# A softmax branch's low-key product on 64 rows, two heads side by side in TensorE

### What does this kernel compute?

```
def diff_attention(q, k, v, lam):
    # q, k: (B, H, 2, S, d) with H = 4, S = 512, d = 64
    scale = d ** -0.5
    def block(qblk):
        s = jnp.einsum('bhtqd,bhtkd->bhtqk', qblk, k) * scale
        p = jax.nn.softmax(s, axis=-1)
        w = p[:, :, 0] - lam * p[:, :, 1]
        return jnp.einsum('bhqk,bhke->bhqe', w, v)
...
def hybrid_layer(x, layer, ...):
    h = rms_norm(x, norm_g)
    proj = jnp.einsum('bsd,dc->bsc', h, w_in)
    ...
    qb = apply_rope(b_q ...); kb = apply_rope(b_k ...)
    o_b = diff_attention(qb, kb, vb, lam)
    ...
    return x + jnp.einsum('bsd,de->bse', mixed, w_out)
```

### Which lines change?

The low query is still written to the other head's rows, but VectorE now writes the low keys into the head's own rows, with one subtraction for the query and one for the keys in place of one for both. The DMA copies of the second mixer's low keys are gone, and `scores(0)` waits for `b_parts` (VectorE's low parts) and for the two copies of high keys alone. For `scores(0)` to `scores(3)` the order of matmuls is now: both heads' products with the high keys over 128 rows, then both heads' products with the low keys over the own 64 rows, rows 0 to 63 for one head and 64 to 127 for the other. The product of low query and low key is no longer computed for this mixer. The third mixer's scores keep their form.

```diff
-        copied = [sig(f"copied{n}", 4 * 16) for n in range(2)]
+        copied = [sig("copied0", 2 * 16), sig("copied1", 4 * 16)]
...
+        def low_query(eng, t, n, head):
+            own, other = rows_of(head), rows_of(1 - head)
+            return eng.tensor_tensor(yh[other, q_of(n, head), :], t[own, 0, :], yh[own, q_of(n, head), :].bitcast(F32), ALU.subtract)
+
+        def low_key(eng, t, n, head):
+            own = rows_of(head)
+            return eng.tensor_tensor(yh[own, low_of(n, head), :], t[own, 1, :], yh[own, high_of(n, head), :].bitcast(F32), ALU.subtract)
...
-                    def copy_low(n):
-                        act.wait_ge(*(b_parts, c_parts)[n].at(G, 1))
+                    def copy_low():
+                        act.wait_ge(*c_parts.at(G, 1))
                         for head in range(2):
-                            copy_rows(n, low_of, head, 1 - head)
+                            copy_rows(1, low_of, head, 1 - head)
...
                     swap_halves("ck")
-                    copy_low(0)
...
                         if u == 1:
-                            copy_low(1)
+                            copy_low()
...
                         dve.wait_ge(*qk_high.at(G, head + 1))
-                        ins = low_parts(dve, w, 0, head)
+                        low_query(dve, w, 0, head)
+                        ins = low_key(dve, w, 0, head)
...
                         if p == 0:
-                            pe.wait_ge(*copied[0].at(G, 64))
+                            pe.wait_ge(*copied[0].at(G, 32))
+                            pe.wait_ge(*b_parts.at(G, 1))
                             pe.wait_ge(*att_ready.at(G, 1))
...
-                        n = p // 4
+                        if p < 4:
+                            q = slice(P * p, P * p + P)
+                            for head in range(2):
+                                pe.matmul(score[head][:, :], yh[:, q_of(0, head), q], yh[:, high_of(0, head), :], start=True, stop=False)
+                            for head in range(2):
+                                own = rows_of(head)
+                                pe.matmul(score[head][:, :], yh[own, q_of(0, head), q], yh[own, low_of(0, head), :], start=False, stop=True).then_inc(score_done.sem, 1)
+                            return
                         for half in range(2):
...
```

More of the change, by code:

```diff
@@ L1403, in scores @@
                             pe.wait_ge(*copied[1].at(G, 64))
-                        n = p // 4
+                        if p < 4:
[6 more added lines that the diff above has]
+                            return
                         for half in range(2):
-                            head, b = (half, p) if n == 0 else ((p - 4) // 2, 2 * (p % 2) + half)
+                            head, b = (p - 4) // 2, 2 * (p % 2) + half
                             q = slice(P * b, P * b + P)
-                            pe.matmul(score[half][:, :], yh[:, q_of(n, head), q], yh[:, high_of(n, head), :], start=True, stop=False)
-                            pe.matmul(score[half][:, :], yh[:, q_of(n, head), q], yh[:, low_of(n, head), :], start=False, stop=True).then_inc(score_done.sem, 1)
+                            pe.matmul(score[half][:, :], yh[:, q_of(1, head), q], yh[:, high_of(1, head), :], start=True, stop=False)
+                            pe.matmul(score[half][:, :], yh[:, q_of(1, head), q], yh[:, low_of(1, head), :], start=False, stop=True).then_inc(score_done.sem, 1)
                     def turn_weights(u):
```

### What did one profiled run look like?

How to read it: one execution, slowest core, us unless ns; L and a number is a source line. 1 busy time by engine, 2 the same in 40 slices (tenths; PEclk the granted TensorE clock), 3 DMA queues, 4 the chain that set the end, 5 groups by cost and what they waited for, 6 DMA issues and landing times.

```text
span 1221.3 us, 17501 instructions
## 1 busy us (share of the span) xinstructions
PE 1200.3 (98%) x5764; PEld 975.9 (80%) x5764; DVE 704.6 (58%) x1077; ACT 442.7 (36%) x800; POOL 832.1 (68%) x598
## 2 busy tenths in 40 slices
PE   7999999999999999999999999999999999999997
PEld 5877888788878887687888778887888798777886
DVE  6776327632753375677658842584257435648753
ACT  6425523542454236100253463245314532450011
POOL 5787377738772976677849863875498548857881
PEclk9999999999999999999999999999999999999999
DMA  7333633453354336474244362526252715366622
GB/s 244 102 108 119 174 104 104 130 148 120 94 148 121 120 103 164 164 257 155 91 150 140 97 173 84 157 76 187 74 162 86 191 52 155 103 173 224 219 72 69
DMA packets 119950, 165.39 MB, mean 135 GB/s; under 512 B 73696, under 2 KB 77280, under 8 KB 119520
## 3 DMA queue, kind: packets, MB, share of 16 engines
q1 hardware_dynamic: 96960, 119.83, 31.5%
q10 hardware_dynamic: 22944, 44.98, 12.3%
HBM read 122.83 MB, written 25.17 MB: 121 GB/s over the span
## 4 chain that ended last, share of the span: by engine, by line
PE 92%; DVE 4%; issue 1%; ACTq 1%; DMA 1%; ACT 1%; POOLq 0%; POOL 0%; DVEq 0%
PE proj L1252 53%; PE proj L1356 10%; PE turn L1499 4%; PE score L1499 3%; PE score L1409 3%; PE mbank L1426 2%; PE score L1410 2%; PE obank L1426 2%; PE turn L1419 2%; PE mbank L1499 2%; PE obank L1499 2%; PE proj L1270 1%; PE obank L1445 1%; PE mbank L1244 1%; DVE yl L1163 1%
## 5 line engine op out<-in xcount | busy, mean ns | idle before, releaser
L501 POOL TENSOR_TENSOR wl<-raw_w,wh 128x512 fp32r<-128x512 f32 x352 | 507.5, 1462 | 31.7 <-POOL wh L492 31.7
L1252 PE MATMUL proj<-hh,wh 128*128 128x512 f32 x1016 | 401.5, 395 | 0.5 <-DVE big L1190 0.5
L492 POOL TENSOR_SCALAR wh<-raw_w 128x1024 fp32r<-128x1024 f32 x176 | 211.1, 1200 | 274.0 <-issue 101.0
L1252 PE MATMUL proj<-hh,wl 128*128 128x512 f32 x1016 | 397.1, 391 | 0.0
L1252 PE MATMUL proj<-hl,wh 128*128 128x512 f32 x1016 | 396.3, 390 | 0.0
L1252 PEld LDWEIGHTS proj<-hh,wh 128*128 128x128 f32 x1016 | 190.8, 188 | 40.9 <-issue 1.3
L1252 PEld LDWEIGHTS proj<-hh,wl 128*128 128x128 f32 x1016 | 190.7, 188 | 41.0
L1252 PEld LDWEIGHTS proj<-hl,wh 128*128 128x128 f32 x1016 | 191.0, 188 | 38.9
L612 ACT ACTIVATE six<-big 128x512 f32<-128x512 f32 x23 | 14.4, 625 | 198.1 <-DVE big L1190 198.1
L1001 DVE TENSOR_TENSOR group<-big,group 128x512 f32<-128x512 f32 x24 | 37.5, 1614 | 71.7 <-ACT big L709 71.4
L1041 DVE CUSTOM_DVE_ANT_0 six<-score,lmask 128x512 f32<-128x512 f32 x64 | 42.7, 683 | 58.7 <-PE score L1410 58.7
(11 more groups left out here) (246 smaller groups left out, 1982.1 us busy)
## 6 DMA issues: line engine op xcount, KB each, us to landing
raw_w<-weights SPq DMA_DIRECT2D x175, 512.0 KB, 3.4
gate_scratch<-gstage ACTq DMA_DIRECT2D x48, 256.0 KB, 2.7
six<-gate_scratch ACTq DMA_DIRECT2D x16, 768.0 KB, 4.8
big<-big ACTq DMA_DIRECT2D x64, 128.0 KB, 3.6
yh<-yh ACTq DMA_DIRECT2D x64, 128.0 KB, 2.4
big<-turn_scratch SPq DMA_DIRECT2D x64, 128.0 KB, 3.3
turn_scratch<-w SPq DMA_DIRECT2D x8, 512.0 KB, 5.0
turn_scratch<-group SPq DMA_DIRECT2D x8, 512.0 KB, 4.7
```

The lines of the kernel that those rows point to most:

```text
L492: pool.tensor_scalar(wh[:, slot, :, :], src, 1.0, 1.0, ALU.mult, ALU.mult).then_inc(pool_high.sem, 1)
L501: ins = pool.tensor_tensor(wl[:, slot, half, :], src[:, half, :], wh[:, slot, half, :].bitcast(F32), ALU.subtract)
L1252: last = pe.matmul(dst, a[:, slot, k, :], b[:, k, :], start=(k == 0 and a is wh and b is hh), stop=(k == KT - 1 and a is wl))
```

### What were the times without the change?

| what | value |
|---|---|
| timed runs | 1222.44, 1222.57, 1222.79 us |
| span of the profiled execution | 1221.3 us |
| PE (TensorE matmul) busy | 1200.3 us, 98% |
| DVE (VectorE) busy | 704.6 us, 58% |
| ACT (ScalarE) busy | 442.7 us, 36% |
| POOL (GpSimd) busy | 832.1 us, 68% |
| granted TensorE clock, mean | 0.998 |
| share of PE in the chain that ended last | 92% |
| L1409, high-key matmuls, 128 of them | 55.9 us busy, 396 ns median |
| L1410, low-key matmuls, 128 of them | 50.5 us busy, 395 ns median |

### What was predicted before the run?

The prediction took TensorE to bound the kernel, busy 98% of the span. Row-form changes net of paired matmuls added 5.1 us and shorter waits took off 2.0: +3 us, to 1225.6 us, range 1216 to 1231 us.

### Did it help?

Change in run time: +0.14%.

In 21 runs each, the changed kernel took 1224.63 us (1223.78 to 1226.2) and the kernel before 1222.82 us (1221.93 to 1223.86): a ratio of 1.0014, 95% interval 1.0008 to 1.002. The change makes the kernel slower by 1.8 us, or 0.14%. About 0.35 us of it lies outside the profiled span: in the runs of the kernel before beside the experiments the time stands 1.83 us (median) above the span of the same run, in those of the changed kernel 2.18 us. No run says why.

A forecast was written before the change was run, and what follows sets the result against it.

The forecast's parts named there:

- one for one: Whole kernel: TensorE busy 98% of the span, score-block waits small, so changes to its own time reach the end nearly fully.
- The cost of a change of form, read from another stage: Each of 32 score blocks: 0.19 us lost going in, about 0.2 going out, 0.23 saved; +5.1 us in all.
- the pair's own streaming time: Way out of the 64-row pair: 0.10 us taken off 0.31 us, leaving a loss of about 0.2 us.
- The waits that the forecast let go: Before score blocks: TensorE waited 2.3 us for VectorE's attention sum; some 2 us should go with low-key copies and ScalarE's issuing.
- The two extra VectorE instructions are cheap and hidden: VectorE, per head pair: two added instructions were claimed cheap and hidden, with no time of their own in the sum.

### Why was the prediction right, and where a step of it was off?

**The main cause.** The forecast was +3 us, to 1225.6 us in a range of 1216 to 1231; measured were +1.8 us and 1224.63 us. The direction and the main mechanism were right. The size put the result into the class within 0.2%, which had a chance of 0.22, and not into the one of slower by over 0.2%, which had 0.51. The change makes the kernel slower because each of the second mixer's 32 score blocks takes 0.154 us longer on TensorE, 4.9 us in all. Two 64-row matmuls side by side do save the 0.23 us of one full matmul, but the block now changes from 128 rows to 64 and back, and the two changes cost 0.38 us. With the low-key product put back on 128 rows and everything else left as changed, the blocks were as long as before (1.17 us against 1.32 in the changed kernel) and the kernel took 1221.8 us beside 1223.33 for the kernel before, 1.5 us faster instead of 1.8 us slower. With a second 64-row stretch in every block the block grew to 1.95 us and the kernel took 1243.12 us.

**TensorE's own time did not go into the end one for one.** The prediction held that it would, nearly. The 4.9 us that the blocks grew by came to 1.7 us with the row form put alone into the kernel before, and to 2.8 to 3.3 us between the changed kernel and the one with its blocks back on 128 rows. The rest was taken up by waits that became shorter: in the changed kernel some 1.9 to 2.6 us in front of the first blocks and 0.9 us in front of the fourth ones. By this estimate 1.4 to 2.1 us are left of the 4.9, and 1.8 us were measured.

**The cost of a change of form, read from another stage, held.** The prediction took the gaps around the first mixer's 64-row matmuls (0.42 us in, 0.2 us of loss out) and carried them over to the score blocks: 0.16 us a block, +5.1 us. Measured were 0.154 us and +4.9 us. It had to take off the pair's own streaming time by an estimate of 0.10 us for 128 columns, and that estimate was good enough. The Trainium skill, "TensorEngine Tiling (Array Packing)", Key Properties, says that changing the tiling mode, and not just the tile, drains TensorE. The trace agrees that the two forms do not overlap as full matmuls do, and gives the price: 0.33 us from a full matmul to the pair and 0.42 us from the pair to the next full one, each with some 0.10 us of weight load that nothing covers, where full ones follow at 0.23 us. The Trainium skill, "TensorEngine Tiling (Array Packing)", Theoretical Speedup, gives up to 2 times for a small dimension of at most 64; here a single pair between two changes loses.

**The waits that the forecast let go went, in part for another reason.** The prediction let 2 us of TensorE's 2.3 us of waits for the attention sum go, because ScalarE is no longer held for VectorE's low parts before its gate. In the traces 2.6 us in front of the first block went: 1.9 us in the first group and 0.7 us in the sixth. The 0.7 us had gone as well in the kernel with copies and hold kept and only the row form changed, where the wait in the first group stayed at 1.7 us; so 1.9 us go with the copies and the hold, close to the forecast. That the gate comes earlier is seen in the second group. Before, ahead of its first score block at 200.66:

```profile
189.84 4.34 DVE L370 TENSOR_TENSOR yh<-w,yh 64x1024 fp32r<-64x1024 f32 x2 [1.13 <-ACT yh L732]
...
194.74 1.25 ACTq L737 DMA_DIRECT2D yh<-yh  x2
196.10 0.60 ACT L774 ACTIVATE group<-proj 128x512 f32<-128x512 f32 x1 [3.38 <-issue]
...
198.72 1.49 DVE L1030 TENSOR_TENSOR group<-att 128x512 f32<-128x512 f32 x1
```

and in the same group after, ahead of its first score block at 199.91:

```profile
187.87 1.81 DVE L376 TENSOR_TENSOR yh<-w,yh 64x512 fp32r<-64x512 f32 x1 [1.13 <-ACT yh L742]
...
192.84 1.68 DVE L381 TENSOR_TENSOR yh<-w,yh 64x512 fp32r<-64x512 f32 x1
193.34 0.60 ACT L783 ACTIVATE group<-proj 128x512 f32<-128x512 f32 x1 [2.59 <-PE proj L1262]
...
196.53 0.69 DVE L1040 TENSOR_TENSOR group<-att 128x512 f32<-128x512 f32 x1
```

The sum ended 0.4 us ahead of the block before and 2.7 us ahead after, because the gate (L774, L783) no longer stands behind the issues of two copies. But TensorE waited for the sum in neither of the two. In the first group, where the 1.9 us went, the sum began no earlier than before, at 78.99 against 78.83 us: VectorE's four low parts, which end at 76.97 us there, now hold it as long as the gate had. What changed is its place against GpSimd's rotation. Before:

```profile
78.72 2.38 POOL L539 TENSOR_TENSOR big<-big,cos 128x1024 f32<-128x1024 f32 x1 [2.01 <-DMA big<-big]
78.83 2.81 DVE L1030 TENSOR_TENSOR group<-att 128x512 f32<-128x512 f32 x1
```

After:

```profile
78.99 0.69 DVE L1040 TENSOR_TENSOR group<-att 128x512 f32<-128x512 f32 x1
79.28 2.66 POOL L549 TENSOR_TENSOR big<-big,cos 128x1024 f32<-128x1024 f32 x1 [2.85 <-DMA big<-big]
```

The sum took 2.81 us where it began 0.11 us behind GpSimd's product, and 0.69 us where it began 0.29 us ahead of it. The other traced kernels without copies and hold had it ahead by 0.2 to 0.5 us, the one with the row form alone 0.07 us behind. So the 2 us that the forecast took off were right in size, but hung on a few tenths of a us: with 2.81 us the sum would have ended 1.5 us behind the block's start at 80.28 (an estimate from these rows). That is luck in part. With ScalarE held and the copies issued again, but not waited for, the kernel took 1231.33 us: it is the hold with its issues, not the landing, that costs. The prediction's sum left out a second wait, for the softmax in front of the fourth block, which became 2.4 us shorter. Before, one such wait of 1.0 us stood in the list:

```profile
PE score L1409 <- ACT six L789: 1.0, 1, 1.0
```

Of the 2.4 us, 1.4 us in two groups, this wait among them, went also in the kernel with the copies gone and full-row blocks, so they are not the longer blocks'. The other 0.9 us, some 0.15 us in each of six groups, went with the row form alone and stayed with full-row blocks: there the longer blocks take up a wait that was there.

**"The two extra VectorE instructions are cheap and hidden" was half wrong.** They are hidden but not cheap: VectorE's low parts of a group took 4.34 us in two instructions before and 6.65 us in four after, in seven of the eight groups (first rows of the two fences of the second group above; from 187.87 to 194.52 after). That costs nothing as long as the attention sum behind them still ends ahead of the score block, here by 2.7 us. With ScalarE's gate held for them again it did not in two groups, and that kernel came out 8.0 us slower than the one before, not the 3.7 to 5.7 us expected. How much of the difference is the longer subtractions and how much the lowered clock behind the waits was not tried apart.

**What stays open.** The row form alone, put into the kernel before, measured +1.7 us, the same as the whole change's +1.8 us, while no copies and no hold beside full-row blocks measured -1.5 us. The two sum to +0.2 us; whether the 1.6 us to the whole are the waits that both parts share or noise cannot be told within intervals of about 1 us each. Open is also why the changed kernel takes 0.35 us more outside its profiled span.

### What carries over to other kernels?

Count the changes of row form before counting the rows that are saved: a 64-row pair of 512 columns saved 0.23 us here, and going there and back cost 0.38 us, so a pair alone among full matmuls of 512 columns lost. What such a change costs could be read beforehand from another stage of the same kernel that already did it. A copy taken away may pay less through its landing than through the engine that was held to issue it; look at what stands behind the issue on that engine's queue.

### What did the runs show of the hardware?

- Two 64-row matmuls on different halves started within 0.01 us of each other, also with 512 columns. A change between 128 and 64 rows took 0.32 to 0.44 us from start to start instead of 0.23, and the matmul behind it was some 0.10 us longer by weight load that nothing covers; a block with four changes was 0.63 us longer than one with two and an overlapped pair.
- A VectorE instruction with both inputs in SBUF was held by GpSimd's. In the changed kernel the attention sum took 0.69 us in the six groups where it began ahead of GpSimd's rotation, and 2.82 us in the third group, where it began at 316.17, behind the start of GpSimd's product, and ended at 318.99, 0.55 us behind the end of it. The rows of the first group above show both cases.

  The Trainium skill, "SBUF — State Buffer", section "SBUF: two separate sides", says that a VectorE operation with two SBUF inputs and a GpSimd operation that reads SBUF exclude each other for the whole instruction. The trace agrees. The low parts show it too: in the second group after, each of the four subtractions of 512 columns ended 0.53 to 0.55 us behind the end of a GpSimd instruction, and in the same group before each of the two of 1024 columns 1.07 to 1.09 us behind one. Four were held four times (6.65 us) and two twice (4.34 us); the one subtraction after that met no GpSimd instruction, the last of the third group, took 0.69 us.
- After a wait of 1.96 us TensorE's granted clock stood at 1.2 GHz for 3.4 us in the kernel with ScalarE held, and likewise after one of 1.72 us in the kernel before with the row form alone. A wait of 2.00 us in the first of these two and one of 1.71 us in the kernel before were not followed by such a stretch. A wait of about that length could thus cost more than its own time, and did not always.
